# A hybrid mLSTM and S5 encoder step in fp32r splits on eight cores: the S5 gate product in rows, and several steps moved past the splitting of weights

## What was changed

The diff touches these places. (1) w_glu is multiplied with rows stationary, as w_out is: 12 products of 512 columns per unit, result [80, 512] in bank c; ScalarE copies it to `glu_row`, TensorE turns it (`turn_gate`), ScalarE takes the sigmoid from PSUM. `gate_sums` on VectorE goes. Turn 0 stands behind unit 34, turn 1 behind the head products. The first output unit waits for the sigmoids of half c in banks 0 and 1. (2) `matrices_lo(0)` stands ahead of `own_u(1)`. (3) "keys" moves from (26, 0) to (24, 4). (4) Own steps 8 to 13 stand ahead of `lo(31)`. (5) n is computed as columns: 16 + 4 products with one column, summed by VectorE, turned by TensorE behind output index 14, stored from `n_out`; the load of `n_old` goes. (6) At a turn all hidden banks come first, then the low halves of the second w_down unit among the hidden low parts.

```diff
-    (23, 3): [("tail", 0)], (23, 4): [("tail", 1)], (26, 0): [("keys", 0)], (26, 1): [("exps", 0)],
+    (23, 3): [("tail", 0)], (23, 4): [("tail", 1)], (24, 4): [("keys", 0)], (26, 1): [("exps", 0)],
...
+            def turn_gate(c):
+                pe.wait_ge(glu_copied, c + 1)
+                for k in range(4):
+                    m = pe.transpose(psum[:, c, TO * k:TO * (k + 1)], glu_row[:, c, P * k:P * (k + 1)],
+                                     ident[0:TO, 0:TO])
+                m.then_inc(glu_turned, 1)
...
             for n in range(U_GLU, U_OUT):
                 c, j = divmod(n - U_GLU, 2)
-                        pe.matmul(psum[:, bank, first:first + 2 * TO], w[0][:, tile_cols],
-                                  zz[:, 4 * j + k, :, :].rearrange("p r t -> p (r t)"),
...
-                        m = pe.matmul(psum[:, bank, first:first + TO], w[1][:, tile_cols], zz[:, 4 * j + k, 0, :],
...
+                row_unit(n, psum[0:TO, c, :], (zz[:, :, 0, :], zz[:, :, 1, :]), slice(0, TO), 4 * j, j == 0, j == 1
+                         ).then_inc(unit_done, 1)
+                if n == U_GLU + 2:
+                    turn_gate(0)
...
             m.then_inc(num_done, 1)
+            turn_gate(1)
             def out_bank(c):
-                pe.wait_ge(glu_evac, c % 2 + 1)
+                if c < 2:
+                    pe.wait_ge(gate_ready, 4 * c + 4)
...
+                    for h in range(H):
+                        for t in range(PT):
+                            pe.matmul(psum[:, 5, h:h + 1], kw[:, t, h, :], ones[:], start=(t == 0), stop=(t == PT - 1))
+                    for h in range(H):
+                        m = pe.matmul(psum[:, 5, H + h:H + h + 1], kw_s[:, h, :], ones[0:DSEQ, :], start=True, stop=True)
...
+                if i == 14:
+                    pe.wait_ge(n_ready, 1)
+                    pe.transpose(psum[0:2 * H, 5, P:2 * P], n_col[:], ident[:]).then_inc(n_done, 1)
...
             def gate_part(c):
-                act.wait_ge(glu_evac, c + 1)
+                act.wait_ge(glu_turned, c + 1)
...
             def glu_copy(c):
+                act.activation(glu_row[:, c, :], psum[0:TO, c, :], ACT.Copy).then_inc(glu_copied, 1)
...
             own_u(0)
+            matrices_lo(0)
             own_u(1)
-            matrices_lo(0)
...
+            own_steps(8, 14)
             lo(31)
-            own_steps(8, 2 * FR)
+            own_steps(14, 2 * FR)
...
+            dve.wait_ge(n_done, 1)
+            dve.tensor_copy(n_col[:, 0:H], psum[:, 5, 0:H])
+            after(dve.tensor_tensor(n_col[:, H:], n0[:], decay[:], ALU.mult))
+            dve.tensor_tensor(n_col[:, H:], n_col[:, H:], psum[:, 5, H:2 * H], ALU.add).then_inc(n_ready, 1)
+            lo(U_OUT + 13)
+            lo(U_OUT + 14)
             dve.wait_ge(n_done, 2)
+            dve.tensor_copy(n_out[:], psum[0:2 * H, 5, P:2 * P]).then_inc(n_ready, 1)
+            for n in range(U_OUT + 15, U_FFN + 1):
                 lo(n)
...
+                    for c in range(banks):
                         hidden_bank(b, c)
+                    lo_half(second, 0)
+                    hidden_lo(b, 0)
+                    hidden_lo(b, 1)
+                    lo_half(second, 1)
+                    for c in range(2, banks):
+                        hidden_lo(b, c)
                     continue
-                    if n + 2 < N_UNITS:
+                    if n + 2 < N_UNITS and (stage != "up" or FFN_UNIT[n][2] < KT - 1):
                         lo(n + 2)
```

More of the change, by code:

```diff
@@ L92 @@
 OUT_BANK = [0, 1, 6, 7]
-GLU_PLACE = [(0, 0), (0, 160), (0, 320), (6, 0), (1, 0), (1, 160), (1, 320), (7, 0)]
 V_BANK = [2, 3, 4, 5, 6]
@@ L318, in build @@
     s5_out = at("s5_out", [PAIRS, 2, 2, P], M + 90 * KB)
-    NP = 64
-    n_rows = at("n_rows", [NP + 1, 2, H, P], VA1_AT + (TT - 1) * 2 * VA1 * 4)
+    n_out = at("n_out", [2 * H, P], M + 41.5 * KB)
+    n_col = at("n_col", [P, 2 * H], M + 42 * KB)
     X2 = XT + 32 * KB
+    glu_row = at("glu_row", [TO, 2, 512], M + 79.75 * KB)
     cts = at("cts", [P, H, VA1], X2)
-    n_old = at("n_old", [1, H, P], X2 + 6 * KB)
     kw = at("kw", [P, PT, H, P], X2 + 8 * KB)
@@ L1020, in _ @@
                 c, j = divmod(n - U_GLU, 2)
[L1021 to L1026, removed]
-                        pe.matmul(psum[:, bank, first:first + 2 * TO], w[0][:, tile_cols],
-                                  zz[:, 4 * j + k, :, :].rearrange("p r t -> p (r t)"),
-                                  start=(j == 0 and k == 0 and first == 0), stop=False)
-                        m = pe.matmul(psum[:, bank, first:first + TO], w[1][:, tile_cols], zz[:, 4 * j + k, 0, :],
-                                      start=False, stop=(j == 1 and k == 3 and b % 4 >= 2))
-                m.then_inc(unit_done, 1)
+                row_unit(n, psum[0:TO, c, :], (zz[:, :, 0, :], zz[:, :, 1, :]), slice(0, TO), 4 * j, j == 0, j == 1
+                         ).then_inc(unit_done, 1)
+                if n == U_GLU + 2:
+                    turn_gate(0)
             pe.wait_ge(qg_ready, 1)
@@ L1571, in after, with lo_half @@
                 dve.wait_ge(dve_chain, chained[0])
+            def lo_half(n, i):
+                half = halves_of(n)[i]
+                dve.wait_ge(hi_ready, 2 * n + i + 1)
+                dve.tensor_tensor(lo_of(n)[:, half], raw_of(n)[:, half], hi_of(n)[:, half].bitcast(F32),
+                                  ALU.subtract).then_inc(lo_ready, 1)
             def lo(n):
[L1575 to L1578, removed]
+                lo_half(n, 0)
+                lo_half(n, 1)
             def mean_of(dst, sums, width):
@@ L1910, in _ @@
                 lo(n)
[L1912 to L1919, removed]
             def gate_product(q):
@@ L1932, in gated_lo @@
                                   ALU.subtract).then_inc(ob_lo, 1)
-            gate_sums(0)
             lo(U_OUT)
@@ L1937, in _ @@
             gated_lo(0)
-            gate_sums(1)
             lo(U_OUT + 1)
@@ L1984, in _ @@
                 lo(n)
-            dve.wait_ge(n_done, 2)
[L1987 to L1993, removed]
+            dve.wait_ge(n_done, 1)
[4 more added lines that the diff above has]
+            lo(U_OUT + 14)
+            dve.wait_ge(n_done, 2)
+            dve.tensor_copy(n_out[:], psum[0:2 * H, 5, P:2 * P]).then_inc(n_ready, 1)
+            for n in range(U_OUT + 15, U_FFN + 1):
                 lo(n)
@@ L2053, in _ @@
                 if stage == "turn":
-                    for c in range(BLOCK_BANKS[b]):
+                    banks, second = BLOCK_BANKS[b], FFN_FIRST["down", b] + 1
+                    for c in range(banks):
                         hidden_bank(b, c)
-                        if c:
-                            hidden_lo(b, c - 1)
-                    hidden_lo(b, BLOCK_BANKS[b] - 1)
+                    lo_half(second, 0)
[4 more added lines that the diff above has]
+                        hidden_lo(b, c)
                     continue
                 for n in range(FFN_FIRST[stage, b], FFN_FIRST[stage, b] + (KT if stage != "down" else 4 * BLOCK_BANKS[b])):
-                    if n + 2 < N_UNITS:
+                    if n + 2 < N_UNITS and (stage != "up" or FFN_UNIT[n][2] < KT - 1):
                         lo(n + 2)
@@ L2236, in _ @@
             for s, name in enumerate(("n_p", "n_s")):
-                pool.dma_start(o[name], n_rows[NP:, s, :, :]).then_inc(out_stored, 16)
+                pool.dma_start(o[name][0], n_out[H * s:H * (s + 1), :]).then_inc(out_stored, 16)
             pool.wait_ge(fin_ev, 1)
```

15 lines of the change are left out of this document (2 added, 13 removed).

## The computation

```
h    = rmsnorm(x) ; proj = h @ w_in                 # q k | v | og | gates | u
qk   = silu(causal_conv(proj[:, :1024]))            # 4 taps
mLSTM, 4 heads, chunked: num, den, c_new (4 x 256 x 128), n_new = decay*n0 + sum_s ws*k_s
S5:  state[t] = lam*state[t-1] + B u[t]  (complex, 64 groups x 64) ; y = C state + d*u
z    = gelu(y)
out_b = z * sigmoid(z @ w_glu + b_glu)              # w_glu 1024 x 1024
x    = x + rmsnorm(concat(out_a, out_b) @ w_out)
x    = x + rmsnorm((silu(hf @ w_gate) * (hf @ w_up)) @ w_down),  hf = rmsnorm(x)
```

## Baseline

| | us |
|---|---|
| median of three executions | 1002.6 |
| fastest, slowest | 986.58, 1027.06 |
| the profiled execution | 991.85 |
| its span on the slowest core (6) | 990.0 |
| fastest core (5) | 969.4 |

### Its profile

One profiled execution on the slowest core, in us unless ns is written; L12 is line 12 of the kernel. 1 busy time (PEld: TensorE's weight loads), 2 busy tenths in 40 slices (PEclk: granted clock), 3 DMA queues, 4 the chain that ended last, 5 costly groups with the idle time before them and its releaser, 6 DMA issues.

```text
span 990.0 us, 11724 instructions; the slowest of 8 cores (969.4 to 990.0 us)
## 1 busy us (share of the span) xinstructions
PE 888.4 (90%) x4553; PEld 642.5 (65%) x4553; DVE 655.2 (66%) x862; ACT 506.3 (51%) x668; POOL 237.7 (24%) x448
## 2 busy tenths in 40 slices
PE   1599999999997988877899989998999998999786
PEld 1477899888765755655766566565666665666453
DVE  1553486386218777365447788788888888888775
ACT  1533333334233542221548457875777775777663
POOL 0000594037948789830000100000000000000001
PEclk9699999999998989798759989999999999999988
DMA  9964127531441445556749979999999999999990
GB/s 152 166 75 130 44 51 77 57 73 43 95 109 44 131 131 91 62 128 215 280 165 310 311 265 330 337 347 338 332 344 345 325 344 349 325 332 344 333 360 27
DMA packets 56578, 205.82 MB, mean 208 GB/s; under 512 B 16081, under 2 KB 16277, under 8 KB 39674
## 3 DMA queue, kind: packets, MB, share of 16 engines
q1 hardware_dynamic: 55246, 199.84, 69.5%
q0 software_dynamic: 1088, 4.14, 1.5%
q10 hardware_dynamic: 188, 1.09, 0.3%
HBM read 203.24 MB, written 1.82 MB: 207 GB/s over the span
## 4 chain that ended last, share of the span: by engine, by line
PE 69%; DMA 10%; DVE 7%; SPq 7%; ACT 4%; issue 2%; POOL 0%; POOLq 0%; ACTq 0%; DVEq 0%
PE psum L665 39%; PE psum L698 16%; DMA raw<-in_w_in 8%; SPq L579 5%; PE psum L679 3%; DMA raw<-in_w_down 2%; DVE lo L1577 2%; ACT hi L1167 2%; PE psum L1027 2%; PE psum L708 2%; PE psum L1030 1%; SPq L582 1%; PE psum L744 1%; PE psum L762 1%; PE psum L795 1%
## 5 line engine op out<-in xcount | busy, mean ns | idle before, releaser
L1577 DVE TENSOR_TENSOR lo<-raw,hi 128x1024 fp32r<-128x1024 f32 (+1 forms) x384 | 441.1, 1193 | 218.2 <-ACT hi L1167 217.4
L1167 ACT ACTIVATE hi<-raw 128x1024 fp32r<-128x1024 f32 (+1 forms) x384 | 371.4, 1017 | 221.8 <-PE psum L665 104.5
L698 PE MATMUL psum<-hi,xt_hi 128*128 128x512 f32 x320 | 135.8, 424 | 23.2 <-DVE lo L1577 14.9
L665 PE MATMUL psum<-hi,ht_hi 128*80 128x512 f32 x352 | 139.4, 396 | 3.8 <-DVE ht_lo L2032 1.7
L665 PE MATMUL psum<-lo,ht_hi 128*80 128x512 f32 x352 | 138.9, 395 | 0.0
L665 PE MATMUL psum<-hi,ht_lo 128*80 128x512 f32 x352 | 138.7, 394 | 0.0
L698 PE MATMUL psum<-hi,xt_lo 128*128 128x512 f32 x320 | 130.8, 409 | 0.0
L698 PE MATMUL psum<-lo,xt_hi 128*128 128x512 f32 x320 | 129.8, 406 | 0.0
L698 PEld LDWEIGHTS psum<-hi,xt_hi 128*128 128x128 f32 x320 | 77.9, 244 | 36.3 <-DVE lo L1577 10.8
L2251 POOL TENSOR_TENSOR xres<-xres,mix 80x512 f32<-80x512 f32 x3 | 4.2, 1406 | 396.2 <-DVE mix L2073 396.2
L698 PEld LDWEIGHTS psum<-lo,xt_hi 128*128 128x128 f32 x320 | 77.9, 244 | 9.1
(11 more groups left out here) (391 smaller groups left out, 1201.7 us busy)
## 6 DMA issues: line engine op xcount, KB each, us to landing
raw<-in_w_down SPq DMA_DIRECT2D x44, 1024.0 KB, 25.3
raw<-in_w_in SPq DMA_DIRECT2D x32, 1024.0 KB, 9.7
raw<-in_w_gate SPq DMA_DIRECT2D x32, 1024.0 KB, 14.1
raw<-in_w_up SPq DMA_DIRECT2D x32, 1024.0 KB, 17.3
raw<-in_w_out SPq DMA_DIRECT2D x16, 1024.0 KB, 7.5
raw<-in_w_gate SPq DMA_DIRECT2D x16, 768.0 KB, 20.3
raw<-in_w_up SPq DMA_DIRECT2D x16, 768.0 KB, 21.3
xrow<-in_x_rows SPq DMA_DIRECT2D x4, 1024.0 KB, 31.9
```

Of the source, the lines that this page charges most:

```text
L665: m = pe.matmul(psum[0:TO, banks[c], :], row_tiles[rp][:, tile, :], w[wp][:, 512 * c:512 * (c + 1)], start=(first and wp == 0 and rp == 0) ...
L698: m = pe.matmul(psum[:, V_BANK[t], :], rows(rp, 4 * j + k, t), w[wp][:, 512 * k:512 * (k + 1)], start=(j == 0 and k == 0 and wp == 0 and r ...
L1167: act.activation(hi_of(n)[:, half], raw_of(n)[:, half], ACT.Copy).then_inc(hi_ready, 1)
L1577: dve.tensor_tensor(lo_of(n)[:, half], raw_of(n)[:, half], hi_of(n)[:, half].bitcast(F32), ALU.subtract).then_inc(lo_ready, 1)
```

## Expected

It took the end of the weight stream, saturated from the first feed-forward units, plus one turn and twelve units as the bound. Terms of 27.5 us, 32.5 on the slowest core, gave 959.4 profiled and 970 as median; range 945 to 993.

## Timing with the edit

The kernel now needs 2.8% less time.

The changed kernel takes 969.9 us, the median of four runs, against 1004.7 beside it; the ratio is 0.9724 with a 95% interval of 0.9659 to 0.979. The forecast was 970. Its profiled execution took 961.75 us (before: 991.85).

A forecast was written before the change was run, and what follows sets the result against it.

The forecast's parts named there:

- Own inputs: First own input product: low matrices one own_u earlier shorten its wait on VectorE, 2.1 us gained, bounds 0 and 5.
- Keys: Key rows from unit 26 to 24: the wait for ScalarE's copy goes, 9.0 us on core 6, 0 on core 2.
- Own recursion: Last eight own steps: six move into VectorE's 6.6 us wait before unit 31's low half, 6.05 us gained, bounds 0 and 6.4.
- Gate product and heads: Gate stage: 34.4 us falls to 18.7 with 512-column products, 1.1 lost in output units; net 14.6, bounds 4.4 and 18.
- n as columns: Output stage: twenty one-column products at 2.3 us replace row products, 1.7 idle at unit 15; net 0.5 gained, bounds -1.5 and +2.5.
- Feed-forward turns: Turns of three blocks: 2.4 us each in blocks 0 and 1, worth 0 at the end; block 2 gains 4.3, bounds 0 and 5.
- The sum: All terms: 27.5 us on cores 0 to 3, 5 and 7; slowest core from 990.0 to 957.5, by 32.5.
- The rival that the stream would not follow: Queue in 480:520: only 13 of 20 us idle recovered, slowest core gains 26.1, time 976.5; chance 0.14.

The follow-up runs named there:

- gate_only: The kernel before with only the gate product in rows and its turns: 999.5 us against 1016.2 before, ratio 0.9843 (0.9805 to 0.9881).
- after_third: The changed kernel unaltered, on a chip with die 0 at 0.81 through the feed-forward stage: 998.6 us against 1028.0 for the kernel before.
- gate_old: The changed kernel with the gate product of before (columns, sums on VectorE): 1013.9 us against 1000.7 for the changed kernel.

## Review

### Why the forecast came out, step by step

That 970 was forecast and 969.9 measured is luck: the median of four lies halfway between 962.58 and 977.16. The forecast's sum is better held against the profiled execution, 959.4 forecast and 961.75 measured, and there too errors of both signs in its terms cancel.

**Own inputs**, forecast 2.1. TensorE's wait does fall by about 2 (5.7 to 3.5), but on leading cores the next weights land when they land: 0.2 at unit 24, 1.4 on late ones. Over-sized; it was a wait beside a transfer.

**Keys**, forecast 9.0 on core 6 and 0 on cores like core 2. The wait is gone, some 5 us on late cores and 0.3 on leading ones. Right in kind, but 9.0 was the price of one core in one execution: of the four late cores before, two waited 2.2 and 4.6 us for the key rows and cores 1 and 2 not at all or 0.2.

**Own recursion**, forecast 6.0: measured 6.5 +/- 1.1 and 6.1 +/- 1.7 on the two dies, and the wait is 0.4 where 0.5 was forecast. This step held.

**Gate product and heads**, forecast 34.4 to 18.7 and 1.1 lost behind: net 14.6. Eight-core means are 34.2 and 17.7. The low stretch at the start, forecast at 5 us, was 5.8 to 6.0 us on three cores (18.8 us for the stage), 2.7 to 3.4 us on three (17.5) and absent on two (16.2). The first five output units took 16.8 where 17 were forecast, with the gap of 1.5 us before unit 40; what they lost came back before n, where the kernel before had another low piece of 3.4 us, so that from the first output product to n it is 40.4 against 40.5. The step holds with 16.5 instead of 14.6; gate_only gave 16.0. The rule of the Trainium skill ("TensorE: Matmul & The Clock Gate", Part 4: PE-mode transpose) that transposes do not keep the clock up did no harm: the two turns of four transposes took 0.44 and 0.49 us between dense products, and core 2 of gate_only was at 1.00 through the whole stage with them.

**n as columns**, forecast 0.5 gained. This step failed: it took the 7.3 us of the earlier trace rows for 64 products, where the loop has 32, each recorded twice, so that a load and product cost 0.228 and not 0.114. Twenty of them are 4.6 and were 5.1. The stall of 1.7 was right (1.5). The low clock around one-column products was not foreseen. In all 2.4 to 4.0 us lost at the first feed-forward product, of which the end sees 2.3 +/- 0.9 at the full clock and 3.5 +/- 0.5 at 0.81.

**Feed-forward turns**, forecast 4.3, from block 2 alone. 2.8 +/- 0.8 at the full clock: the last landing is no later with the old turns (934.9 against 936.3 on die 1), so the first two turns are worth nothing beside the queue. The second unit's split starts at 910.04 and the first down product runs at 913.96, 3.9 us behind it instead of the forecast 2.8, as the hidden banks still waited for the low half of the first unit. Where the clock is 0.81 all three turns count, 8.4.

**The sum**: 27.5 for most cores and 32.5 for the slowest; measured at TensorE's end 23.9 on leading cores and 28.0 on late ones, and 30.0 for the slowest span. The first feed-forward product, forecast 24 us earlier, comes 21.1 earlier on leading cores and 24.4 on late ones. The rival that the stream would not follow had the right limit, the 20 us of idle queue, but none of it was left over (0.99 and 1.00 in 480:520). Its mechanism shows in the table all the same: of 23 to 26 us at the issue of unit 52, 19 land, and 20 to 24 of the last unit's.

By the Trainium skill ("DMA: Bandwidth & Descriptors", Specifications), about 358 GB/s for a core, the queue would have run some 6% faster. With 48 us of TensorE's work taken off it still moved 336 to 339 GB/s, so the row was the limit.

What stays open: why one core of each pair gets its w_in weights late, which sets the slowest core; no experiment touched it.

### What to carry to other kernels

Where a weight queue is full behind a slow stage, look at how long it was idle in that stage: 20 us here, of which 19 came back at the landing of unit 52. That nothing beyond the idle time can come back is argued from these two numbers; no experiment tried a larger gain. Below it TensorE's time passed to the end nearly whole: gate_only shortened the stage by some 17 us (34.2 before, 16.2 or 17.7 now) and the end by 16.0. Ask which resource sets the pace for each grant of the clock: at 336 to 339 GB/s and nearly the full clock 48 us of TensorE's work were free, at 0.81 its stalls counted, so the same edit was worth 2.8 us on one die and 8.4 on the other. Before dividing a row's busy time by its count, hold the count against the loop.

### What the hardware showed that I had not expected

A granted clock of 0.81 stands between the two levels on some chips. In the two profiled executions compared above it never occurs, with all eight cores dense for 380 us. In the experiments it came in pieces on three dies (15 us each on two of them, up to 67 us on the third), for 15 to 82 us in all on a fourth, and for the whole feed-forward stage on two. Core 0 of after_third there:

```profile
700.00:860.00 160.00, 159.01 (x619) 103.23 (x618) 122.61 (x109) 103.74 (x109) 0.00 (x0) 0.82 0.94 318
```

TensorE is idle for 1 us of 160 and the queue is down to 318 GB/s: 3.3 us for a unit of 1.05 MB, where the full queue brings one in 3.1 and the full clock multiplies it in 2.8. The Trainium skill ("TensorE: Matmul & The Clock Gate", Part 1: The HAM clock gate) tells of such a third state, 13/16 of the clock for a die on which three cores run dense matmuls; the dies at 0.81 agree, and the first two profiles do not.

The lower level of the clock does not need an idle engine. TensorE was busy in all of the 20 us of gate_old's stretch with products of 160 and 80 columns and stood at 0.50, and it fell to 0.77 and 0.83 on average around twenty products of one column (recorded as forty). In n's place products of 512 columns had 1.00; in the gate's they had 1.00 on two of the eight cores of the changed kernel and up to 6.0 us at the lower level, at the start, on the others.
